# A decoder layer on eight cores: one order of scores and FFN banks for blocks 1 to 7, and another order of loads in the first FFN

### What is the reference?

```python
D_MODEL = 1024; BATCH = 8; SEQ = 4096; HEAD_DIM = 64; N_ATT_HEADS = 8; D_FF = 2816
# per sequence: x (4096, 1024) float32; mod = silu(c) @ ada_w + ada_b gives shift, scale, gate of each part
h = modulate(rmsnorm(x, norm1_g), sh1, sc1)
x = x + 0.5 * g1 * swiglu(h, ffn1_w_gate, ffn1_w_up, ffn1_w_down)      # (silu(h@Wg) * (h@Wu)) @ Wd
h = modulate(rmsnorm(x, norm2_g), sh2, sc2)
x = x + g2 * hybrid_mixer(h, ...)
#   proj = h @ w_in -> q, k, v, forget logits, gate_b, gate_c, xc
#   att: causal softmax(q.k/8 + F[t] - F[s]) @ v, 8 heads of 64, F = cumsum(log sigmoid(forget))
#   cv = gate_b * short_conv(gate_c * xc)   (3 taps)
#   y = rmsnorm of each group of 64 of [att, cv], then y @ w_out
h = modulate(rmsnorm(x, norm3_g), sh3, sc3)
x = x + 0.5 * g3 * swiglu(h, ffn2_w_gate, ffn2_w_up, ffn2_w_down)
return rmsnorm(x, final_g)
```

### Which lines change?

`EARLY` goes from 4 to 0, so that blocks 1 to 4 of the token mixing also send the scores of two steps adjacent and give the FFN two banks. In the first FFN the statistics, the normalised rows and the stores of the second norm stand one chunk earlier, and for blocks 3 to 7 SyncE issues the down weights of half 1 ahead of the next rows of x.

```diff
-EARLY = 4
+EARLY = 0
@@ TensorE, ffn1
-                        if fc == (14 if i == 2 else 7):
+                        if fc == (13 if i == 2 else 6):
                             norm_stats("n2", i - 1)
@@ ScalarE, ffn1
-                s0, r0, h0 = (8, 15, 16) if i == 2 else (1, 8, 9)
+                s0, r0, h0 = (8, 14, 15) if i == 2 else (1, 7, 8)
@@ VectorE, ffn1
-                h0 = 16 if i == 2 else 9
-                s0 = 9 if i == 2 else 2
+                h0 = 15 if i == 2 else 8
+                s0 = 8 if i == 2 else 1
@@ SyncE
             for i in range(3, NB):
                 store_x1(i - 1)
                 load_d1(i, 0)
+                load_d1(i, 1)
                 load_x(i + 1)
-                load_d1(i, 1)
@@ GpSimd
-                f0 = 17 if i == 2 else 10
+                f0 = 16 if i == 2 else 9
                 if f0 <= fc < f0 + 4:
                     store_h2(i - 1, 2 * (fc - f0))
                     store_h2(i - 1, 2 * (fc - f0) + 1)
```

### What did one profiled run look like?

How to read it: one execution, slowest core, us unless ns; L and a number is a source line. 1 busy time by engine, 2 the same in 40 slices (tenths; PEclk the granted TensorE clock), 3 DMA queues, 4 the chain that set the end, 5 groups by cost and what they waited for, 6 DMA issues and landing times.

```text
span 2983.2 us, 42760 instructions; the slowest of 8 cores (2957.3 to 2983.2 us)
## 1 busy us (share of the span) xinstructions
PE 2835.1 (95%) x13550; PEld 1233.9 (41%) x13550; DVE 1186.5 (40%) x1931; ACT 1441.2 (48%) x2453; POOL 236.1 (8%) x440
## 2 busy tenths in 40 slices
PE   4999999999999999999999999999999999999997
PEld 2444444444444434444443344334334333433343
DVE  4323544544544454344353344325225322412343
ACT  4102142323333354445555655655774777588631
POOL 1010211111110010000000000000000000000000
PEclk9999999999999989999999999999999999999999
DMA  9483767966875444345345335325324522512253
GB/s 244 109 157 98 210 139 169 194 147 152 190 143 140 151 145 150 120 128 189 113 131 183 104 116 182 94 86 173 110 85 130 167 87 88 182 60 76 78 184 113
DMA packets 109462, 411.43 MB, mean 138 GB/s; under 512 B 14208, under 2 KB 14208, under 8 KB 102400
## 3 DMA queue, kind: packets, MB, share of 16 engines
q1 hardware_dynamic: 86112, 294.37, 32.6%
q0 software_dynamic: 23136, 114.33, 17.2%
HBM read 404.99 MB, written 72.37 MB: 160 GB/s over the span
## 4 chain that ended last, share of the span: by engine, by line
PE 80%; DMA 8%; ACT 5%; issue 3%; DVE 2%; POOL 1%; SPq 0%; DVEq 0%; ACTq 0%; POOLq 0%
PE pb L588 19%; PE pb L437 14%; PE pb L600 10%; PE pb L457 8%; PE pb L636 7%; DMA wd<-s1d 6%; PE pb L571 6%; PE pb L510 5%; PE pb L687 4%; PE pb L543 4%; ACT pt L868 3%; PE pb L531 2%; PE pb L425 1%; DMA ada_early<-adae 1%; DMA xb<-xc 1%
## 5 line engine op out<-in xcount | busy, mean ns | idle before, releaser
L868 ACT ACTIVATE pt<-pb,biasT 128x512 bf16<-128x512 f32 (+3 forms) x1152 | 672.9, 652 | 325.4 <-PE pb L510 318.9
L588 PE MATMUL pb<-hF,wsl 128*128 128x512 bf16 x2816 | 712.8, 380 | 9.0 <-DVE sg L1261 6.0
L588 PEld LDWEIGHTS pb<-hF,wsl 128*128 128x128 bf16 x2816 | 268.2, 98 | 349.2 <-issue 58.3
L636 PE MATMUL pb<-pt,Vc 128*128 128x512 bf16 (+3 forms) x1152 | 331.8, 367 | 15.8 <-POOL pt L1644 6.0
L1261 DVE SCALAR_TENSOR_TENSOR sg<-th,pb 128x512 bf16<-128x512 f32 x176 | 121.0, 688 | 558.4 <-ACT th L927 450.2
L437 PE MATMUL pb<-hT,W1g 128*128 128x512 bf16 x1408 | 336.6, 380 | 5.9 <-ACT hT L784 5.5
L808 ACT ACTIVATE sl<-pb 128x512 bf16<-128x512 f32 x176 | 104.4, 594 | 481.1 <-PE pb L437 480.8
L600 PE MATMUL pb<-actT,wsl 128*128 128x512 bf16 x1408 | 331.8, 379 | 3.3 <-DVE actT L1269 2.7
L437 PE MATMUL pb<-hT,W1u 128*128 128x512 bf16 x1408 | 333.7, 380 | 0.0
L457 PE MATMUL pb<-actT,wd 128*128 128x512 bf16 x1192 | 272.7, 388 | 26.3 <-DMA wd<-s1d 21.9
L755 ACT ACTIVATE sq<-xb 128x512 bf16<-128x512 f32 x256 | 146.1, 621 | 171.2 <-DMA xb<-xc 60.5
(11 more groups left out here) (146 smaller groups left out, 2272.7 us busy)
## 6 DMA issues: line engine op xcount, KB each, us to landing
wsl<-sin SPq DMA_DIRECT2D x88, 512.0 KB, 3.6
wsl<-s2g SPq DMA_DIRECT2D x88, 512.0 KB, 4.0
wsl<-s2u SPq DMA_DIRECT2D x88, 512.0 KB, 3.7
ada_late<-ada POOLq DMA_DIRECT2D x96, 256.0 KB, 9.6
wsl<-s2d SPq DMA_DIRECT2D x64, 384.0 KB, 3.1
wsl<-s2d SPq DMA_DIRECT2D x64, 320.0 KB, 2.9
wd<-s1d SPq DMA_DIRECT2D x48, 384.0 KB, 18.0
wsl<-sout SPq DMA_DIRECT2D x32, 512.0 KB, 4.0
```

The source lines that it names most:

```text
L588: mm = e.matmul(ps[:], wv[:, kc, (fc % 2) * 128:(fc % 2 + 1) * 128], hF[:, kc, :], start=(kc == 0), stop=(kc == 7))
L636: mm = e.matmul(po[:, n0:TB], Vc[:, kb, pr, c0:c0 + 128], pt[:, (2 * s + half) % 6, n0:TB], start=(kb == 0), stop=(kb == nkb - 1))
L868: e.activation(pt[:, (2 * s + half) % 6, n0:TB], ps[:, n0:TB], AF.Exp, bias=biasT[:, kb, h:h + 1], scale=0.125).then_inc(a_p, 1)
```

### What were the times without the change?

| | before |
|---|---|
| median of the runs | 2982.61 us |
| the profiled execution, its time | 2985.03 us |
| its span in the profile (cores 2957.3 to 2983.2) | 2983.2 us |
| TensorE matmul busy | 2835.1 us (95%) |
| ScalarE busy | 1441.2 us (48%) |
| VectorE busy | 1186.5 us (40%) |
| mean rate of the DMA | 138 GB/s |
| granted clock of the cores | 0.987 to 0.993 |

### What did the forecast say?

TensorE was taken to bound the kernel, busy 2835 of 2983 us. Gains of 21 (first FFN), 22 (adjacent scores) and 6 (exponentials) less 8 (two banks) gave 41 us, so 2942 us, range 2918 to 2965.

### Faster or slower?

Run time went down by 0.94%.

The kernel takes 2957.76 us after the change (median of 20 runs; before, over 20 runs, 2981.44 us). The ratio of the runs is 0.9906, 95% interval [0.9878, 0.9934]: 28 us faster by this ratio, 20 to 36 us by its interval. (On some executions of either kernel one half of the chip runs at a lower clock; they are left out of every ratio here, but not of the medians.)

A forecast was written before the change was run, and what follows sets the result against it.

The forecast's parts named there:

- First FFN, forecast 21 us: First FFN: down weights of the second half issued over ten chunks ahead of use, removing nearly all 21.9 us of TensorE's waits.
- The second norm one chunk earlier costs nothing: First FFN: moving the second norm one chunk earlier costs no time on TensorE; no gain was counted for it.
- Rows of x in time for their squares: First FFN: rows of x leave just after the first half's last down group, about when before, and should arrive in time.
- Adjacent scores, 0.10 us a step: Token mixing, blocks 1 to 4, 224 steps: adjacent scores save about 0.10 us a step, 22 us in all.
- 6 us of waits for exponentials: Token mixing: of 19.1 us for which scores wait on ScalarE's exponentials, 6 us are saved; blocks 5 to 7 keep theirs.
- two banks at 8 us over blocks 1 and 2: Token mixing: with two FFN banks for four, gate banks come free late at times behind exponentials and pair-end work, costing 8 us.
- The way to a slower kernel, stalls of 1.3 us at every gate group: Blocks 1 to 3: roughly 60 gate groups stall, 78 us, plus 25 us from late x rows: 3037 us; over 2% slower 0.02.

### Why was the prediction right, and where a term was off?

The forecast was 2942 us, within 2% of before; measured were 2957.76 us, 28 us faster (20 to 36, by the ratio of the runs) where 41 were forecast. Direction, range and the mechanism of the first FFN held; in the token mixing the charge for two FFN banks was mis-sized, and its cause was another. The main cause of the measured gain is that the down weights of the first FFN's second half no longer wait in SyncE's queue behind a load of x that waits for the norm: with the first FFN's edits alone the kernel took 2963.65 us, 21 us less than before (ratio 0.9929), and with the mixing's order alone 2976.01 us, 11 us less (0.9963).

- **First FFN, forecast 21 us:** measured 21 us (15 to 28) with these edits alone. TensorE's waits for these weights, 8.5 to 21.9 us by core before, are zero on all cores. That the number fits so well is in part luck: the forecast took the waits of the slowest core, and left out that the matmuls behind a wait ran slower. On that core the stage gave 31 us, 21.9 of waits and 9.1 of TensorE's busy time, and 3 us came back as a longer block 0; over the eight cores the waits were 14 us in the mean, and the stage ended 21 us earlier.
- **"The second norm one chunk earlier costs nothing":** true, but it was credited with nothing either. With that edit alone, and SyncE's old order, the kernel took 2959.31 us and waited for no down weights; with SyncE's new order alone 2960.51 us (one run each). Each is enough. The queue stood at the rows of x, whose load waits for the norm; it helps as much to let the norm finish earlier as to put the weights ahead.
- **Rows of x in time for their squares:** true; after the change they left at 834.8 us in block 6, right behind the last down group of the first half, and the squares ran from 851.3 us without a wait.
- **Adjacent scores, 0.10 us a step, and 6 us of waits for exponentials:** true for blocks 3 and 4, which became 6.0 and 11.5 us shorter over 144 steps; leaving out TensorE's idle time they became 14.6 us shorter, which is 0.10 us a step. The waits of scores fell from 19.1 to 10.9 us; against them stand 4.3 us of new waits for gate groups in these two blocks, for which the forecast charged nothing.
- **The step that missed, two banks at 8 us over blocks 1 and 2:** the forecast let them eat the 8 us that these 80 steps save, so come out even. They lost 9 us, so by this sum the term was about 17 us. And its main cause was not the one named, gate groups late at times behind exponentials and pair-end work, but two events: a gate group that closes while ScalarE does a group norm, with one table load in block 1 and two in block 2, waits 3.8 and 4.0 us for its tanh. TensorE stopped for 3.2 and 3.8 us and then ran at half clock (granted 0.50) for much of the next 5 us. With the FFN work spread anew in blocks 1 and 2, so that the group norms fall behind the last gate group or into down groups, block 1 fell from 212.7 to 205.9 us and block 2 from 218.6 to 212.7, and the kernel took 2940.95 us (ratio to before 0.9857). Even so the two blocks saved only 1.9 us against before (206.1 and 214.4 us), so some 6 of the 8 us stay lost: TensorE's idle time in them was 10.8 us against 6.9, and the rest isn't explained.
- **The way to a slower kernel, stalls of 1.3 us at every gate group:** it didn't occur with the scores two steps ahead. With them one step ahead it comes near: two banks in blocks 2 to 4 and the old order of scores gave 14 waits for 22 gate groups, 16.4 us, in block 3 alone, and 3024.73 us in all (one run).

The Trainium skill, "ScalarE: Activation LUTs", section What ACT_TABLE_LOAD costs, gives about 1283 ns for a table load and about 2.66 us for a whole switch with its drain. The trace agrees on the load, 1.28 us twice around the group norm; from the end of the exponentials to the start of the tanh it shows 1.3 us in all, so the measured switch takes half of the figure of the Trainium skill, and no drain is seen in it.

How the gain from the mixing alone (11 us by the runs, 8.5 us by the blocks of one trace) divides further isn't settled; the interval, 7 to 16 us, covers both.

### What carries over to other kernels?

An engine that issues loads in order holds everything behind the load whose condition comes last: look at when each load is issued, not only at how long it takes, and either move the condition earlier or that load back. When fewer buffers are to do, ask for every stretch where the consumer is away (a table load, a norm, another queue's work), and put those stretches where no buffer waits for it. A stall of a few us costs more than its length when the clock falls after it, so one long wait can be worse than several short ones of the same sum.

### What did the runs show of the hardware that was not expected?

After TensorE had stood for 3.8 us, its granted clock was 0.50 of full speed (1.2 GHz) over the 4 us from 1486 to 1490, with parts of the stretches before and after; in block 1 a wait of 3.2 us was followed by seventeen matmuls in 5.51 us, 0.32 us each in place of 0.216. Waits of about 1 us, even eleven in one block with 9.1 us in all, left the granted clock of that block at 1.00. The length of the wait alone doesn't tell: in the kernel before, one of 2.7 us in block 1 was followed by full speed, one of 2.3 us in the first FFN by a granted clock of 0.50:

```profile
534.97 3.91 PE L457 MATMUL pb<-actT,wd 128*128 128x512 bf16 x10 [2.33 <-DMA wd<-s1d]
...
1294.37 1.67 PE L600 MATMUL pb<-actT,wsl 128*128 128x512 bf16 x7 [2.74 <-DVE actT L1269]
```

The spread between the cores before, 26 us of span, came mostly from the first FFN: its end lay 25 us apart by core. With the whole change the spread of the spans is 7 us. The waits for weights are not all of it: with the first FFN's edits alone no core waited for them, and the spans still lay 20 us apart.
